# PEER decoder trunk: whole-row normalisation on VectorE, and fourteen gathered rows per layer on TensorE

## The chip, the cores and the metric

The kernel runs on one core of one Trainium2 chip. Times are device microseconds (us) of one launch. In the rows PE is TensorE (PEld its weight loads), DVE is VectorE, ACT is ScalarE, POOL is GpSimd and SP is SyncE. A queue's name with a q behind it (SPq) is its DMA issue.

## The reference

Two layers over 256 tokens of width 2048, in float32. Layer 0 mixes tokens by sliding-window attention, layer 1 by differential attention; each is followed by a PEER block, where every token fetches 128 of 16384 experts.

```python
for i in range(DEPTH):                                  # DEPTH = 2
    mix = sliding_window_gqa(...) if i == 0 else differential_attention(...)
    x = layer_norm(ALPHA * x + mix, ln1_g[i], ln1_b[i])
    x = layer_norm(ALPHA * x + peer_ffn(x, peer_w_q[i], peer_subkeys[i], peer_u[i], peer_v[i]),
                   ln2_g[i], ln2_b[i])

# peer_ffn: product-key routing gives e (128 experts per token) and gates g, then
act = gelu(sum_d(u[e] * x))                             # 128 rows of u per token
out = sum_e((g * act)[e] * v[e])                        # 128 rows of v per token
```

## The kernel before

The 256 tokens are two blocks, t = 0 and t = 1, of 128 tokens on 128 partitions; `xt[:, t, :]` holds block t. Every engine has its own instruction list, written out in program order, and the engines meet at semaphores. A layer goes through these stages.

**Projections** (36 weight chunks in layer 0, 64 in layer 1, each in two halves of 128x1024). SyncE streams a half into `raw`. ScalarE rounds it to `w_hi` (`high_part`, L548). The remainder raw - w_hi goes to `w_lo` in two parts: GpSimd the first 512 columns (`low_part`, L448), VectorE the last 512 (L1073). TensorE multiplies hi*hi, lo*hi and hi*lo (L814 to L816), four halves in flight. Between the halves the attention steps are woven in: VectorE adds the bias (`bias`, L1131 on), ScalarE takes exponentials, VectorE divides (`norm`, L1153 to L1164), TensorE transposes (`turn`, L909) and multiplies by the values (`values`).

**First normalisation** (`layer_norm`, L1085). VectorE aggregates the statistics of both blocks, ScalarE takes the roots, then VectorE normalises columns 0 to 1343 of each block in two instructions (L1100, L1102), while ScalarE (`centre`) and GpSimd (`norm_share`, L456 and L459) do columns 1344 to 2047. TensorE turns each block (`transpose_x`, L793), ScalarE and VectorE split it into `xT_hi` and `xT_lo`, and TensorE waits for all eight banks of both before it goes on with the query weights.

**Dots.** GpSimd gathers 256 rows of `peer_u` per partition (L468), VectorE takes a dot product of each (L1281) and does the routing between them.

**Spread and first rows.** For the half of the width from column 1024 on, all experts go through TensorE: the weights are spread out into a dense [expert, token] array by products of one-hot matrices, 16 batches per block of 8 tokens. The batches of t = 0 run beside the dots. In those of t = 1 VectorE makes one of the one-hots (`weighted_hots`, L1311), ScalarE the other, TensorE multiplies (L980), ScalarE moves the result. For columns 0 to 1023 GpSimd gathers the rows of `peer_v` (L486) and VectorE adds each, weighted, to a sum in PSUM (`add_rows`, L1325). VectorE does four rows behind each batch's one-hots, so 64 of the 256 rows lie here. The first 56 rows go round eight slots (`vring`, `vblk`), the later ones round four.

**Experts.** TensorE runs over all 128 blocks of `peer_v` (`all_experts`, L995), which SyncE streams into `vblk`; VectorE meanwhile adds the other 192 rows.

**End of the layer.** `add_half` adds the sums to the residual and takes statistics; the second normalisation is as the first, and both blocks are turned for the next layer, or written out.

Of the kernel before, what the change touches and what calls it, by code (L numbers as in the profile page):

```python
# [27 lines left out]
def decoder_trunk(nc, x, a_w_qkv, a_sinks, a_w_o, b_w_qkv, b_lambda_q1, b_lambda_k1, b_lambda_q2, b_lambda_k2,  # L28
# [22 lines left out]
    POOL_KK = 1  # L51


    POOL_FROM = 1344
# [33 lines left out]
    VWIDE, NWIDE = 2 * VRING, 56  # L88
    assert NWIDE % VWIDE == 0
# [63 lines left out]
    with ExitStack() as ctx:  # L153
# [99 lines left out]
        lo_pool = sem("lo_pool")  # L253
        lo_dve = sem("lo_dve")
# [31 lines left out]
        ln_recip = sem("ln_recip")  # L286
        ln_scaled = sem("ln_scaled")
        ln_done = sem("ln_done")
        ln_pool = sem("ln_pool")
        pool_step = sem("pool_step")  # L290
# [8 lines left out]
        vslot_free = sem("vslot_free")  # L299
        vblk_in = [sem(f"vblk_in{r}") for r in range(VRING)]  # L300
# [32 lines left out]
        def x_bank(n, t):  # L333


            return 4 * (t if n % 2 == 0 else 1 - t)
# [22 lines left out]

        def vslot_clear(l, j):  # L360

            earlier = j - (VWIDE if j < NWIDE + VRING else VRING)
            return l * JOBS + VWIDE + max(earlier + 1, 0)
# [4 lines left out]
        def _(sp):  # L368
# [3 lines left out]
            for l in range(DEPTH):  # L372
                for i, (name, col, q, _g) in enumerate(STREAM[l]):
                    src = W[name, l].rearrange("(q k p) n -> q p k n", p=P, k=KK)[q]
                    for half in range(2):
                        h = 2 * (C0[l] + i) + half
                        if h >= SLOTS:

                            if is_split(h - SLOTS):
                                sp.wait_ge(hi_done, splits(h - SLOTS + 1))  # L380
                                sp.wait_ge(lo_pool, splits(h - SLOTS + 1))
                                sp.wait_ge(lo_dve, splits(h - SLOTS + 1))
# [15 lines left out]
                sp.wait_ge(vslot_free, l * JOBS + NWIDE + VWIDE)  # L398
# [16 lines left out]
        def _(pool):  # L415
# [21 lines left out]
            steps = [0]  # L437

            def low_part(l, i, half):

                h = 2 * (C0[l] + i) + half
                share = POOL_KK
                pool.wait_ge(hi_done, splits(h + 1))
                if h >= SLOTS:

                    pool.wait_ge(w_used, h - SLOTS + 1)
                r = h % SLOTS
                pool.tensor_tensor(w_lo[:, r, 0:share, :], raw[:, r, 0:share, :],  # L448
                                   w_hi[:, r, 0:share, :].bitcast(F32), ALU.subtract).then_inc(lo_pool, 1)

            def norm_share(n, t, gb):

                pool.wait_ge(ln_scaled, n + 1)
                pool.wait_ge(gb_in, 32 * (n // T + 1))
                xs = xt[:, t, POOL_FROM:D]
                pool.tensor_tensor(xs, xs, gb[:, 0, POOL_FROM:D], ALU.mult).then_inc(pool_step, 1)  # L456
                steps[0] += 1
                pool.wait_ge(pool_step, steps[0])
                pool.tensor_tensor(xs, xs, gb[:, 1, POOL_FROM:D], ALU.add).then_inc(ln_pool, 1)  # L459

# [12 lines left out]
            def gather_v(l, t, n, it=0):  # L473
# [4 lines left out]
                for r in range(RING):  # L478
# [5 lines left out]
                    pool.wait_ge(vslot_free, it * (2 * RING) + vslot_clear(l, j))  # L484
# [7 lines left out]
            for l in range(DEPTH):  # L492
# [7 lines left out]

                for i in range(1 if l else 0, WQ_SLOT[l] + CH):
                    low_part(l, i, 0)
                    low_part(l, i, 1)
                    if i == WQ_SLOT[l]:
                        for t in range(T):
                            norm_share(2 * T * l + t, t, gb1)
# [18 lines left out]
                for t in range(T):  # L525
                    norm_share(2 * T * l + T + t, t, gb2)
                if l + 1 < DEPTH:

                    low_part(l + 1, 0, 0)
                    low_part(l + 1, 0, 1)  # L530

        @block.scalar
        def _(a):
# [28 lines left out]

            def centre(n):

                t = n % T
                a.wait_ge(ln_recip, n + 1)
                xs = xt[:, t, POOL_FROM:D]
                a.activation(xs, xs, ACT.Identity, bias=mv[:, t, 4:5], scale=mv[:, t, 3:4]
                             ).then_inc(ln_scaled, 1)
# [874 lines left out]
```

## Time and profile before

| | us |
|---|---|
| median of 3 runs (lowest, highest) | 3512.21 (3510.34, 3512.95) |
| the profiled execution | 3501.12 |
| its span, first to last instruction | 3499.3 |
| DVE busy | 2620.9 (75%) |
| PE busy | 2221.7 (63%) |
| POOL busy | 1892.5 (54%) |
| ACT busy | 890.2 (25%) |

Layer 0 ends about 1681.7 us into the span, layer 1 repeats the same stages with a longer attention part. Shares over the whole span say little here, since every stage has its own limit: the stages are read one by one.

### The profile page before, as it was taken

How to read it: one execution, taken by the hardware profiler on the slowest of the kernel's cores; microseconds unless marked ns; L12 is line 12 of the kernel's file. 1: busy time of each engine (PE TensorE's matmuls, PEld its weight loads, DVE VectorE, ACT ScalarE, POOL GpSimd, SP SyncE). 2: the span in 40 equal slices, each digit the busy share in tenths (PEclk: the TensorE clock that was granted, in tenths of full speed). 3: DMA queues.
4: the chain of work that ended last, by engine and by line, in shares of the span. 5: the costliest groups of instructions: out<-in, count | busy, mean ns of one | idle time of the engine just before them, and what ended most of it. 6: DMA issues, size and time to landing. Idle time of an engine off the chain costs nothing.

```text
span 3499.3 us, 38344 instructions
## 1 busy us (share of the span) xinstructions
PE 2221.7 (63%) x11644; PEld 1973.9 (56%) x11644; DVE 2620.9 (75%) x3726; ACT 890.2 (25%) x1977; POOL 1892.5 (54%) x1334
## 2 busy tenths in 40 slices
PE   7888990013203699997899998970013104799995
PEld 7767880013103688886888877860013104788884
DVE  3754899999999755556466655899999999655556
ACT  3543000039504300000445532000059306200000
POOL 4335676666786443343644444676666785344443
PEclk9999995555555799998899999995555555799997
DMA  6344998999999899998544453998999998999996
GB/s 213 109 127 126 359 407 342 386 384 386 398 422 326 315 373 361 370 385 324 179 151 151 134 162 117 405 403 358 381 382 387 399 421 298 327 376 374 374 382 243
DMA packets 260471, 1094.89 MB, mean 313 GB/s; under 512 B 25728, under 2 KB 26368, under 8 KB 193280
## 3 DMA queue, kind: packets, MB, share of 16 engines
q0 software_dynamic: 147456, 805.37, 58.8%
q1 hardware_dynamic: 110880, 283.15, 23.6%
q10 hardware_dynamic: 2016, 4.93, 0.4%
q8 instruction: 56, 0.92, 0.1%
q14 instruction: 63, 0.52, 0.0%
HBM read 1090.73 MB, written 2.10 MB: 312 GB/s over the span
## 4 chain that ended last, share of the span: by engine, by line
DVE 45%; DMA 23%; PE 16%; issue 8%; POOL 5%; ACT 2%; POOLq 0%; DVEq 0%; SPq 0%; ACTq 0%
DVE ring L1281 24%; DMA vring<-in_peer_v_dram,idxs 19%; DVE ps L1325 7%; PE ps L814 5%; PE ps L815 5%; PE ps L816 5%; DMA ring<-in_peer_u_dram,idx 4%; POOL ring L468 3%; DVE onehot L1311 2%; ACT prob L619 1%; DVE topi L1216 1%; DVE pos L1216 1%; POOL vring L486 1%; ACT w_hi L548 1%; DVE top L1213 1%
## 5 line engine op out<-in xcount | busy, mean ns | idle before, releaser
L468 POOL DMA_INDIRECT ring<-in_peer_u_dram,idx x512 | 984.8, 1923 | 464.5 <-issue 210.6
L1281 DVE CUSTOM_DVE_ANT_0 ring<-ring,xt 128x2048 f32<-128x2048 f32 x512 | 1144.8, 2287 | 48.5 <-DMA ring<-in_peer_u_dram,idx 46.8
L1325 DVE SCALAR_TENSOR_TENSOR ps<-vring,act,ps 128x1024 f32<-128x1024 f32 x456 | 587.6, 1289 | 412.7 <-DMA vring<-in_peer_v_dram,idxs 402.7
L995 PE MATMUL ps<-spread,vblk 128*128 (+1 forms) x4096 | 888.5, 380 | 1.4 <-ACT spread L695 1.4
L995 PEld LDWEIGHTS ps<-spread,vblk 128*128 128x128 f32 x4096 | 780.9, 191 | 108.8 <-ACT spread L695 1.9
L486 POOL DMA_INDIRECT vring<-in_peer_v_dram,idxs x456 | 438.1, 961 | 611.8 <-DVE ps L1325 520.0
L448 POOL TENSOR_TENSOR w_lo<-raw,w_hi 128x512 fp32r<-128x512 f32 x216 | 353.9, 1643 | 423.1 <-ACT w_hi L548 403.3
L968 PE MATMUL ps<-ident,pickf 128*128 128x128 f32 x8 | 2.8, 449 | 773.5 <-DVE act L1299 773.5
L980 PE MATMUL ps<-onehot 128*128 128x128 f32 x1024 | 237.3, 425 | 330.0 <-ACT spread L695 201.1
L968 PEld LDWEIGHTS ps<-ident,pickf 128*128 128x128 f32 x8 | 1.2, 204 | 774.3 <-DVE act L1299 774.3
L980 PEld LDWEIGHTS ps<-onehot 128*128 128x128 f32 x1024 | 220.3, 327 | 347.6 <-ACT onehot L688 227.3
L1073 DVE TENSOR_TENSOR w_lo<-raw,w_hi 128x512 fp32r<-128x512 f32 x216 | 166.7, 778 | 307.6 <-ACT w_hi L548 307.1
L548 ACT CAST w_hi<-raw 128x1024 fp32r<-128x1024 f32 x216 | 224.9, 1046 | 246.4 <-PE ps L816 225.8
L814 PE MATMUL ps<-xT_hi,w_hi 128*128 128x256 f32 x928 | 270.6, 292 | 16.2 <-DVE w_lo L1073 13.2
L815 PE MATMUL ps<-xT_lo,w_hi 128*128 128x256 f32 x928 | 265.2, 286 | 0.0
L816 PE MATMUL ps<-xT_hi,w_lo 128*128 128x256 f32 x928 | 265.0, 286 | 0.0
L674 ACT ACTIVATE onehot<-iota_keys,pickT 128x128 f32<-128x128 f32 x768 | 231.3, 392 | 0.1
L771 ACT COPY vout<-ps 128x512 f32<-128x512 f32 x8 | 4.1, 600 | 888.7 <-PE ps L995 888.7
L835 PE MATMUL ps<-xT_hi,raw 128*128 128x256 f32 x768 | 228.4, 379 | 0.0
L835 PE MATMUL ps<-xT_lo,raw 128*128 128x256 f32 x768 | 228.4, 379 | 0.0
L814 PEld LDWEIGHTS ps<-xT_hi,w_hi 128*128 128x128 f32 x928 | 180.6, 195 | 23.1 <-issue 17.8
L815 PEld LDWEIGHTS ps<-xT_lo,w_hi 128*128 128x128 f32 x928 | 181.0, 195 | 0.1
(159 smaller groups left out, 2859.7 us busy)
## 6 DMA issues: line engine op xcount, KB each, us to landing
vblk<-in_peer_v_dram SPq DMA_DIRECT2D x256, 512.0 KB, 6.6
raw<-in_b_w_qkv_dram SPq DMA_DIRECT2D x96, 512.0 KB, 3.7
raw<-in_peer_w_q_dram SPq DMA_DIRECT2D x64, 512.0 KB, 10.1
raw<-in_a_w_qkv_dram SPq DMA_DIRECT2D x40, 512.0 KB, 3.8
raw<-in_a_w_o_dram SPq DMA_DIRECT2D x32, 512.0 KB, 3.8
raw<-in_b_w_o_dram SPq DMA_DIRECT2D x32, 512.0 KB, 4.1
ring<-in_peer_u_dram,idx POOLq DMA_INDIRECT x512, 10.0
vring<-in_peer_v_dram,idxs POOLq DMA_INDIRECT x456, 6.9
```

The source lines that it names most:

```text
L448: pool.tensor_tensor(w_lo[:, r, 0:share, :], raw[:, r, 0:share, :], w_hi[:, r, 0:share, :].bitcast(F32), ALU.subtract).then_inc(lo_pool, 1)
L468: pool.indirect_dma_start(out=ring[:, r, :], out_offset=None, in_=peer_u.rearrange("l e d -> (l e) d"), in_offset=bass.IndirectOffsetOnAxi ...
L486: pool.indirect_dma_start(out=vslot(j), out_offset=None, in_=peer_v.rearrange("l e (h d) -> (l e h) d", d=VG), in_offset=bass.IndirectOffs ...
L548: a.copy(w_hi[:, h % SLOTS], raw[:, h % SLOTS]).then_inc(hi_done, 1)
L814: pe.matmul(out_ap, s_hi, m_hi, start=start, stop=False, skip_group_check=True)
L815: pe.matmul(out_ap, s_hi, m_lo, start=False, stop=False, skip_group_check=True)
L816: return pe.matmul(out_ap, s_lo, m_hi, start=False, stop=stop, skip_group_check=True)
L835: last = pe.matmul(ps[:, lo + b // 2, (b % 2) * 256:(b % 2) * 256 + 256], raw[:, r, kk, b * P:(b + 1) * P], x_[:, k, :].bitcast(F32), star ...
L980: last = pe.matmul(ps[:, 4 + half, q * P:(q + 1) * P], onehot[:, buf, 0, 4 * half + q, :], onehot[:, buf, 1, 4 * half + q, :], start=True, ...
L995: last = pe.matmul(ps[:, c // 2, (c % 2) * T * P:(c % 2 + 1) * T * P], vblk[:, r, c * P:(c + 1) * P], spread[:, :, at_, :], start=first an ...
L1281: v.tensor_tensor_reduce(ring[:, r, :], ring[:, r, :], xt[:, t, :], 1.0, 0.0, ALU.mult, ALU.add, act[:, t, col:col + 1]).then_inc(slot_fre ...
L1325: v.scalar_tensor_tensor(out=acc, in0=vslot(j), scalar=act[:, t, bass.ds(it * stride + col + r, 1)], in1=acc, op0=ALU.mult, op1=ALU.add).t ...
```

## The change

Three things change.

1. GpSimd no longer does arithmetic on weights or on `xt`. `low_part` is one VectorE instruction of 128x1024; `layer_norm` is called for one block at a time and works on whole rows of 2048 columns, with no part for ScalarE or GpSimd beyond the root. The first of its two large instructions no longer waits for the root. After `transpose_x` TensorE no longer waits for all banks: the chunk that reads bank q waits for that bank of block 1. Block 0 is turned in banks 0 to 3 every time (`x_bank`).
2. Of the first 56 `peer_v` rows of a layer every fourth (14) is added by TensorE: ScalarE makes a diagonal matrix of the row's weights (`make_diag`, in the space of `cand`, four of them), TensorE multiplies it with the gathered row (two products of 512 columns) into banks 0 and 1 behind each spread batch of t = 1, and VectorE merges that sum into `xt` once, after batch 14. The loops of t = 1 on TensorE and ScalarE are written out.
3. At the end of the layer VectorE stops four rows short of block 1's last, finishes and normalises block 0, and then does the last four rows and block 1.

```diff
-            eng.wait_ge(ln_pool, n + 1)
-            return 4 * (t if n % 2 == 0 else 1 - t)
+            return 4 * t
...
+        def on_pe(j):
+            return j < NWIDE and j % VRING == VRING - 1
...
-                pe.wait_ge(xT_top, (n + 1) * 4 * T)
-                pe.wait_ge(xT_rest, (n + 1) * 4 * T)
...
+                if half == 0 and g in (0, QKV[l] + 4):
+                    turned_x = ((2 * l + (g > 0)) * T + 1) * 4 + q + 1
+                    pe.wait_ge(xT_top, turned_x)
+                    pe.wait_ge(xT_rest, turned_x)
...
+                for b in range(TB):
+                    batch(b % 2, b // 2)
+                    if b < PE_ROWS:
+                        row = VRING * b + VRING - 1
+                        pe.wait_ge(diag_ready, l * PE_ROWS + b + 1)
+                        pe.wait_ge(*vslot_in(l, row))
+                        for h in range(VG // GROUP):
+                            last = pe.matmul(ps[:, h, :], diag(b), vslot(row)[:, h * GROUP:(h + 1) * GROUP],
+                                             start=b == 0, stop=b == PE_ROWS - 1)
+                        last.then_inc(pe_slot_free, 1)
...
+                def make_diag(b):
+                    if b < PE_ROWS:
+                        col = VRING * b + VRING - 1
+                        if b >= 4:
+                            a.wait_ge(pe_slot_free, l * PE_ROWS + b - 3)
+                        a.mul(diag(b), ident[:], act[:, 0, col:col + 1]).then_inc(diag_ready, 1)
...
                 pe.wait_ge(spread_moved, 2 * TB * T * (l + 1) + 2)
+                pe.wait_ge(pe_rows_merged, l + 1)
...
-                v.tensor_tensor(w_lo[:, r, POOL_KK:HK, :], raw[:, r, POOL_KK:HK, :],
-                                w_hi[:, r, POOL_KK:HK, :].bitcast(F32), ALU.subtract).then_inc(lo_dve, 1)
+                v.tensor_tensor(w_lo[:, r], raw[:, r], w_hi[:, r].bitcast(F32), ALU.subtract).then_inc(lo_done, 1)
...
+                    if b == PE_ROWS:
+                        v.wait_ge(pe_slot_free, pe_rows(l, NWIDE))
+                        xs = xt[:, 0, 0:VG]
+                        v.scalar_tensor_tensor(out=xs, in0=xs, scalar=ALPHA,
+                                               in1=ps[:, 0:2, :].rearrange("p b n -> p (b n)"), op0=ALU.mult,
+                                               op1=ALU.add).then_inc(pe_rows_merged, 1)
```

DVE's list in layer 0, in one attention step (`norm`, then the next `bias`), before:

```order
L1073 TENSOR_TENSOR w_lo<-raw,w_hi 128x512 x2
L1153 TENSOR_TENSOR rd<-rs,sk 128x4
L1154 RECIPROCAL rd<-rd 128x4
L1156 TENSOR_SCALAR prob<-prob,rd 128x128 x4
L1174 TENSOR_TENSOR oT_lo<-ps,oT_hi 128x2x128
```

The same place now:

```order
L1073 TENSOR_TENSOR w_lo<-raw,w_hi 128x1024 x2
L1148 TENSOR_TENSOR rd<-rs,sk 128x4
L1149 RECIPROCAL rd<-rd 128x4
L1151 TENSOR_SCALAR prob<-prob,rd 128x128 x4
L1169 TENSOR_TENSOR oT_lo<-ps,oT_hi 128x2x128
```

The order is the same; the remainder of a half has twice the columns, and nothing of GpSimd's runs beside it.

PE's list at the spread of t = 1 in layer 0, before (`onehot` holds the one-hot matrices, the branch rows close a loop over two batches):

```order
L968 MATMUL ps<-ident,act 128x128
L971 UNCONDITIONAL_BRANCH
L971 ISA
L976 ISA
L980 MATMUL ps<-onehot 128x128 x4
L976 REGISTER_ALU
L980 MATMUL ps<-onehot 128x128 x4
```

The same place now (`cand` holds the diagonals):

```order
L950 MATMUL ps<-ident,act 128x128
L963 MATMUL ps<-onehot 128x128 x8
L980 MATMUL ps<-vring,cand 128x512 x2
L963 MATMUL ps<-onehot 128x128 x8
L980 MATMUL ps<-vblk,cand 128x512 x2
```

Behind each of the first 14 batches stand two wide products with a gathered row.

DVE's list at the end of layer 0, before:

```order
L1334 SCALAR_TENSOR_TENSOR xt<-xt,ps 128x1024
L1341 BN_STATS stats<-xt 128x6 x2
L1334 SCALAR_TENSOR_TENSOR xt<-xt,ps 128x1024
L1341 BN_STATS stats<-xt 128x6 x2
L1334 SCALAR_TENSOR_TENSOR xt<-xt,ps 128x1024
L1341 BN_STATS stats<-xt 128x6 x2
L1089 BN_AGGR mv<-stats 128x2
```

The same place now:

```order
L1322 SCALAR_TENSOR_TENSOR ps<-vring,act,ps 128x1024 x4
L1332 SCALAR_TENSOR_TENSOR xt<-xt,ps 128x1024
L1339 BN_STATS stats<-xt 128x6 x2
L1088 BN_AGGR mv<-stats 128x2
L1089 TENSOR_SCALAR mv<-mv 128x1
L1093 SCALAR_TENSOR_TENSOR xt<-xt,mv,gb_77 128x2048
L1096 RECIPROCAL mv<-mv 128x1
L1097 SCALAR_TENSOR_TENSOR xt<-xt,mv,gb_77 128x2048
L1322 SCALAR_TENSOR_TENSOR ps<-vring,act,ps 128x1024 x4
L1332 SCALAR_TENSOR_TENSOR xt<-xt,ps 128x1024
```

Block 0's second half and its whole normalisation now stand ahead of the last four row additions and of block 1's.

## Rows read from the trace of the kernel before

**Rows 1.** The page: the chain that ended last, by engine.
```profile
DVE 45%; DMA 23%; PE 16%; issue 8%; POOL 5%; ACT 2%; POOLq 0%; DVEq 0%; SPq 0%; ACTq 0%
```

**Rows 2.** Busy time by stretch: projections 0, spread of t = 1, experts, projections 1.
```profile
core 0: us, PE busy (x) PEld busy (x) DVE busy (x) ACT busy (x) POOL busy (x), PEclk, DMA share, GB/s
23.57:300.80 277.23, 252.18 (x1665) 217.62 (x1666) 150.91 (x342) 124.09 (x265) 115.20 (x70) 0.97 0.49 153
1079.40:1194.20 114.80, 59.21 (x256) 54.82 (x256) 111.24 (x190) 74.38 (x176) 56.13 (x66) 0.60 0.85 288
1194.20:1638.70 444.50, 444.41 (x2048) 390.52 (x2048) 244.22 (x191) 0.01 (x1) 180.01 (x210) 1.00 0.98 370
1682.00:2118.00 436.00, 407.89 (x2602) 366.34 (x2601) 240.01 (x413) 199.17 (x324) 208.32 (x127) 0.96 0.52 163
```

**Rows 3.** Waits of PE in the projections: two of layer 0, one of layer 1.
```profile
PE ps L909 <- ACT pT L634: 8.5, 6, 1.6
PE ps L930 <- DVE oT_lo L1174: 6.5, 6, 1.6
...
PE ps L909 <- DVE prob L1164: 16.9, 6, 5.4
```

**Rows 4.** Durations by line (ns, min/median/max), and one group's mean, on DVE.
```profile
L1153 DVE TENSOR_TENSOR rd<-rs,sk x16: 1219/1240/1262, 81.9 to 232.7; 128x4 f32<-128x4 f32 x16
...
L1073 DVE TENSOR_TENSOR w_lo<-raw,w_hi x216: 676/692/1782, 22.1 to 2154.6; 128x512 fp32r<-128x512 f32 x108
...
L1161 DVE TENSOR_SCALAR prob<-prob,rd x32: 274/345/1348, 1761.3 to 2034.5; 128x128 f32<-128x128 f32 x16, 128x256 f32<-128x256 f32 x16
...
L1139 DVE TENSOR_TENSOR mx<-mx,sink 128x4 f32<-128x4 f32 x16 | 3.4, 210 | 0.5
```

**Rows 5.** Timeline (start us, us) of the first normalisation and restart, layer 0.
```profile
305.62 1.61 DVE L1100 SCALAR_TENSOR_TENSOR xt<-xt,mv,gb 128x1344 f32<-128x1344 f32 x1
307.26 2.90 DVE L1102 SCALAR_TENSOR_TENSOR xt<-xt,mv,gb 128x1344 f32<-128x1344 f32 x1
...
319.48 0.69 DVE L1082 TENSOR_TENSOR xT_lo<-ps,xT_hi 128x512 fp32r<-128x512 f32 x1 [1.03 <-ACT xT_hi L555]
...
317.74 3.65 PE L793 MATMUL ps<-ident,xt 128*128 128x128 f32 x16 [2.25 <-POOL xt L459]
322.83 0.35 PE L814 MATMUL ps<-xT_hi,w_hi 128*128 128x256 f32 x1 [1.45 <-ACT xT_hi L555]
```

**Rows 6.** Timeline of one spread batch of t = 1, layer 0.
```profile
1130.39 2.20 DVE L1311 TENSOR_SCALAR onehot<-iota_keys,pickT 128x128 f32<-128x128 f32 x8
...
1131.29 0.94 POOL L486 DMA_INDIRECT vring<-in_peer_v_dram,idxs  x1 [0.39 <-issue]
...
1131.61 3.78 PE L980 MATMUL ps<-onehot 128*128 128x128 f32 x16 [3.50 <-DVE onehot L1311]
1132.52 5.25 DVE L1325 SCALAR_TENSOR_TENSOR ps<-vblk,act,ps 128x1024 f32<-128x1024 f32 x4
...
1137.67 2.20 DVE L1311 TENSOR_SCALAR onehot<-iota_keys,pickT 128x128 f32<-128x128 f32 x8
```

**Rows 7.** Timeline of the ends of layer 0 and of layer 1.
```profile
1644.21 2.72 DVE L1325 SCALAR_TENSOR_TENSOR ps<-vring,act,ps 128x1024 f32<-128x1024 f32 x2 [0.55 <-DMA vring<-in_peer_v_dram,idxs]
...
1656.02 1.97 PE L1012 MATMUL ps<-ident,vout 128*128 128x128 f32 x8 [14.13 <-DVE xt L1334]
...
1657.32 1.22 DVE L1334 SCALAR_TENSOR_TENSOR xt<-xt,ps 128x1024 f32<-128x1024 f32 x1
1658.57 1.29 DVE L1341 BATCH_NORM_STATS2 stats<-xt 128x6 f32<-128x512 f32 x2
...
1681.70 0.35 PE L814 MATMUL ps<-xT_hi,w_hi 128*128 128x256 f32 x1 [2.45 <-DVE w_lo L1073]
...
3460.32 2.72 DVE L1325 SCALAR_TENSOR_TENSOR ps<-vring,act,ps 128x1024 f32<-128x1024 f32 x2 [1.10 <-DMA vring<-in_peer_v_dram,idxs]
...
3488.75 2.86 POOL L459 TENSOR_TENSOR xt<-xt,gb 128x704 f32<-128x704 f32 x1
```

More of the change, by code:

```diff
@@ L380, in _ @@
                                 sp.wait_ge(hi_done, splits(h - SLOTS + 1))
-                                sp.wait_ge(lo_pool, splits(h - SLOTS + 1))
-                                sp.wait_ge(lo_dve, splits(h - SLOTS + 1))
+                                sp.wait_ge(lo_done, splits(h - SLOTS + 1))
                             else:
@@ L436, in _ @@
                                pattern=[[1, 2 * P]], channel_multiplier=-1).then_inc(const_pool, 1)
[L437 to L459, printed above, removed]
             def gather_u(l, row):
@@ L729, in _ @@
                             root(2 * T * l + t)
-                        for t in range(T):
-                            centre(2 * T * l + t)
                         top_xT(2 * l + 1)
@@ L774, in _ @@
                     root(2 * T * l + T + t)
-                for t in range(T):
-                    centre(2 * T * l + T + t)
                 if l + 1 < DEPTH:
@@ L970, in spread_weights, with batch @@
                 g0 = TB * (T * l + t)
[L971 to L983 removed]
+                def batch(buf, it):
+                    for half in range(2):
+                        if half == 0:
+                            pe.wait_ge(hot2_ready, it * 2 + g0 + buf + 1)
+                        pe.wait_ge(hot1_weighed, it * 4 + 2 * (g0 + buf) + half + 1)
+                        pe.wait_ge(spread_moved, it * 4 + 2 * (g0 + buf) + half + 1)
+                        for q in range(4):
+                            last = pe.matmul(ps[:, 4 + half, q * P:(q + 1) * P],
+                                             onehot[:, buf, 0, 4 * half + q, :],
+                                             onehot[:, buf, 1, 4 * half + q, :], start=True, stop=True)
+                        last.then_inc(spread_done, 1)
@@ new lines, in spread_weights @@
+                if t == 0:
+                    with pe.Fori(0, TB // 2) as it:
+                        for buf in range(2):
+                            batch(buf, it)
+                    return
+                for b in range(TB):
+                    batch(b % 2, b // 2)
[7 more added lines that the diff above has]
+                        last.then_inc(pe_slot_free, 1)
@@ L1378, in _ @@
                 residual(l, QKV[l] + 3)
-                layer_norm(2 * T * l, gb1)
+                for t in range(T):
+                    layer_norm(2 * T * l + t, gb1)
                 rest_xT(2 * l + 1)
```

122 lines of the change are left out of this document (54 added, 68 removed).

## Prediction

> **What bounds the kernel now.** Read first the chain that ended last [rows 1]: VectorE holds 45% of it, transfers 23%, TensorE 16%, so no single engine does. Then the stretches [rows 2], since each stage has its own limit. In the projections TensorE is busy 252.2 of 277.2 us in layer 0 and 407.9 of 436.0 in layer 1: it is the bound, and what can be won there is its idle time, 25 and 28 us. In the spread of t = 1 VectorE is busy 111.2 of 114.8 us and TensorE only 59.2: VectorE is the bound. In the experts' stage TensorE is never idle (444.4 of 444.5) and the transfers take 0.98 of their time: neither VectorE's nor GpSimd's relief can shorten it. Between the stages stand the normalisations, where one block after the other passes through three engines [rows 5, 7]. The dots are not touched by the change.
>
> A cost that I need often: VectorE takes 0.69 us for 512 columns [rows 4] and 1.61 us for 1344 [rows 5], so 1.1 ns a column more. By that 1024 columns take 1.26 us and 2048 take 2.39 us (estimates).
>
> **Part 1, projections.** 200 of the 216 split halves lie here, 72 in layer 0 and 128 in layer 1. VectorE's piece of each grows from 0.69 to 1.26 us: plus 0.57. Summed, that is 41 us in layer 0 and 73 us in layer 1. Against that stands what GpSimd's subtraction does to VectorE. The 128x4 operation of L1153 takes 1.24 us all sixteen times, while another 128x4 operation, L1139, takes 0.21 [rows 4]; L1161 takes 0.35 in the median and 1.35 at worst. The long ones lie beside L448. So each attention step gets back about 1.0 us at L1153 in layer 0, and in layer 1 about as much at the same place and up to 1.0 more in the two behind it.
>
> The Trainium skill (SBUF — State Buffer, "Who interferes with whom") says that a VectorE operation with two SBUF inputs, or in a two-port mode, and a GpSimd operation hold a shared port pair in turn and the other blocks. By it every such stretched duration would vanish with GpSimd's arithmetic; L1153's 1.24 us agree with it.
>
> What does the path see? TensorE waits at ends of the attention chain: 8.5 and 6.5 us in six waits each in layer 0 (longest 1.6), 16.9 us in six in layer 1 (longest 5.4) [rows 3]. In that chain one remainder (plus 0.57) stands ahead of the division, which loses 1.0 (layer 0) to 2 us (layer 1). Net minus 0.5 to minus 1.5 us a step, 16 steps a layer, but only where TensorE really waits. I take 8 us for each layer. Bounds: all the idle time that is not the pipeline's start, about 25 and 28; on the other side a loss of 5 each, if remainders that queue behind the long steps of `bias` and `norm` come late. The work that hides the other remainders is TensorE's own three halves in flight.
>
> **Part 2, first normalisation, both layers.** Before: first large instruction at 305.62, block 1 turned from 317.74, TensorE goes on at 322.83 [rows 5]. The piece of 1344 columns takes 2.90 us instead of 1.61 when GpSimd works beside it, so a whole row without it (2.39) is shorter than that part of a row with it. Now: four instructions of 2.39 are 9.6 us, with about 0.7 for the small ones of block 1 and the reciprocals; the first starts about 1.5 earlier, as only one block's statistics and no root stand ahead of it. Block 1 is then ready at 305.6 - 1.5 + 10.3 = 314.4, 3.3 us earlier. TensorE then needs only bank 0 of block 1, which was split at 319.48 + 0.69 = 320.2 and not at 322.8: 2.6 more. Together 5.9, taken as 6 in each layer; range 4 to 8. The first three remainders of the query weights are ahead of the normalisation on VectorE, so they cover the restart.
>
> **Part 3, spread of t = 1.** A batch takes 1137.67 - 1130.39 = 7.28 us [rows 6]: 2.1 for the one-hots and 5.2 for four rows. Without the fourth row VectorE needs 7.28 - 1.31 = 5.97. The others: GpSimd four issues of 0.94 + 0.39, or 5.3, and half of a small one (0.2); ScalarE 74.4 us over 16 batches [rows 2], 4.65 each, and about 0.4 for the diagonal, 5.05. Transfers: 7.28 us at 288 GB/s are 2.1 MB, which at the 370 of the experts' stage [rows 2] need 5.7 us. TensorE is the one in doubt: a batch is 3.4 to 3.8 us for 8 products of 128 columns at a granted clock near 0.5, the 1.2 GHz level; a row adds 1024 columns, as many, so 3.4 more at that level, 1.7 at 2.4 GHz. In all 6.9 to 7.2 us at 1.2 GHz and 3.5 at 2.4. The stretch's mean clock is 0.60 with TensorE half busy, and 0.96 where it is busy 94% [rows 2]. With a load that nearly fills it at 1.2 GHz it will be granted the upper level for a good part, I expect, so VectorE stays the bound with some slips: I take 6.3 us a batch.
>
> The Trainium skill (TensorE: Matmul & The Clock Gate, Part 1) says that the clock has these two levels and follows how busy the engine has lately been. By that rule the added products pay for themselves by raising it; the two mean clocks agree in direction.
>
> 14 batches times (7.28 - 6.3) is 13.7 us. The merge costs 1.22 us (an `xt<-xt,ps` of 1024 columns, [rows 7]) ahead of batch 15's one-hots, and TensorE's experts wait for it: it is on the path. Net 12 in each layer. Bounds: 0 if TensorE paces at 7.2, and 14 x 1.31 - 1.2 = 17. Experts and the 192 later rows start earlier by the same amount. SyncE's block stream waits for TensorE's fourteenth row now, 12 us ahead of the first block's use, which covers it. GpSimd waits for the fourth slot's release by TensorE; the round of eight slots (two batches) covers that at the upper clock level.
>
> **Part 4, end of layer 0.** Take T0, the end of the addition four rows ahead of the last: 1644.21 + 2.72 = 1646.93. TensorE starts layer 1 at 1681.70, T0 + 34.8 [rows 7]. Now from T0: second half of block 0, 1.22 + 1.29 and gaps, 2.6; its normalisation 0.4 + 2.39 + 0.2 + 2.39 = 5.4 (T0 + 8.0); four rows, which landed meanwhile, 5.3 (13.3); `xt` addition 1.2, TensorE's turn of `vout` 2.0 (16.6); second half of block 1 2.6 (19.2); normalisation 5.4 (24.6). Block 0 was turned under that. Then VectorE has eight splits and a remainder, 8 x 0.65 + 1.26 = 6.5, and two small ones: T0 + 31.8. Gain 3. The first weights of layer 1 are requested when block 1's first half is added, at T0 + 14.6, 5 us later than before; ScalarE can round them after its last root (T0 + 20), VectorE needs them at T0 + 30. I cost that at nothing, and at up to 3 if they are late.
>
> **Part 5, end of layer 1.** T0 = 3460.32 + 2.72 = 3463.04; block 1 was ready at 3488.75 + 2.86 = 3491.61, T0 + 28.6, and the last write ended 7.7 us on, at the span's end. Now T0 + 24.6: gain 4, the write unchanged.
>
> **Sum.** 8 + 6 + 12 + 3 in layer 0, 8 + 6 + 12 + 4 in layer 1: 59 us. The profiled execution took 3501.1 (span 3499.3), so 3442; the median of the runs lies 11 us above it, 3512.2, and the forecast for the median is 3453.
>
> **Rivals.**
> (a) TensorE paces the spread. It is at 1.2 GHz through most of it now; if it stays, batches take 7.2 and Part 3 brings 0: 3453 + 24 = 3477. For it: a half-busy engine has not been granted more than 0.60 on average. Against: the load doubles.
> (b) The projections win nothing, since the longer remainder eats what the division gets back: 3453 + 16 = 3469. For it: 114 us of added work. Against: VectorE is busy only 54% there.
> (c) They win most of TensorE's idle time, 40 of 53 us: 3453 - 24 = 3429. For it: the waits named all end on VectorE or just behind it.
> (d) Slower: VectorE's list becomes the bound of the projections and the 0.57 us land on the path of all 200 halves: 114 us, less the 43 of the other parts, 3512 + 71 = 3583. It decides once VectorE needs more than TensorE's 5.6 us per chunk; on average it has (240 + 73) / 64 = 4.9 in layer 1 even with no relief, so only in bursts.
> (e) That rows are not moved at all is excluded: the order of TensorE's list shows them.
>
> **How the numbers follow.** Forecast 0.60, (a) 0.14, (b) 0.12, (c) 0.09, (d) 0.03, something unforeseen 0.02. The range 3425 to 3492 holds the first four, and (a) with (b) together: 3493 nearly. A measurement of this kernel can tell 0.2% from no change, 7 us; faster 0.94, within 0.02, slower 0.04.
>
> **What would show it.** Right: L1148 (the old L1153) near 0.2 us; remainders of 1.2 to 1.3; the stretch of t = 1 about 13 us shorter with a clock above 0.75; batches at 6.0 to 6.5 us; TensorE restarts 6 us sooner at the query weights; the experts' stage again 444 us. Wrong: TensorE waiting for L1073 in the middle of the projections, VectorE waiting for spread batches (a), or transfers at 1.0 in the spread with VectorE waiting for them.

## The result, and the profile after

The changed kernel takes **3404.1 us** in the median of four runs (3401.8 to 3407.6), against 3511.3 for the kernel before on the same chip (four runs): a ratio of 0.9696, interval 0.968 to 0.9713. Forecast were 3453 and a range of 3425 to 3492. The sign was right; the time lies 21 us below the range. The profiled execution took 3401.76 us, its span is 3400.0 and the one before had 3499.3, so 99.3 us are there to be found in the two traces. The other 8 us of the 107 between the medians are how far each profiled execution lies from its own median: 10.2 us before and 2.3 us now.

The page: busy time of each engine, and the chain that ended last, by engine.

```profile
PE 2219.6 (65%) x11756; PEld 1944.8 (57%) x11756; DVE 2618.0 (77%) x3692; ACT 888.1 (26%) x1997; POOL 1494.7 (44%) x1102
...
DVE 46%; DMA 24%; PE 15%; issue 8%; POOL 4%; ACT 2%; DVEq 0%; POOLq 0%; SPq 0%; ACTq 0%
```

VectorE has taken over GpSimd's arithmetic (GpSimd 1892.5 to 1494.7 us) and is still not busier than before (2620.9 to 2618.0). The added work and what vanished with GpSimd's arithmetic cancel.

Busy time by stretch, in the order projections 0, spread of t = 1, experts, projections 1; they answer to [rows 2].

```profile
core 0: us, PE busy (x) PEld busy (x) DVE busy (x) ACT busy (x) POOL busy (x), PEclk, DMA share, GB/s
23.20:286.40 263.20, 250.98 (x1665) 216.58 (x1666) 163.32 (x342) 124.34 (x265) 0.00 (x0) 0.98 0.51 162
...
1059.88:1157.04 97.16, 67.53 (x313) 47.49 (x313) 94.67 (x177) 77.26 (x190) 56.18 (x67) 0.87 0.94 344
1157.04:1601.50 444.46, 444.45 (x2048) 390.56 (x2048) 244.93 (x192) 0.00 (x0) 181.15 (x212) 1.00 0.98 371
1638.48:2052.60 414.12, 401.92 (x2623) 361.89 (x2624) 262.39 (x417) 200.13 (x327) 0.00 (x0) 0.99 0.55 173
```

The windows above are round ones. The whole span, divided at the first start of the operation that opens each stage (so the projections of layer 1 are 437.8 us before and 412.5 now); T0 is the end of the addition four rows ahead of a layer's last:

| us won, layer 0 / layer 1 | predicted | measured |
|---|---|---|
| projections | 8 / 8 | 14.0 / 25.3 |
| first normalisation | 6 / 6 | 5.6 / 5.7 |
| spread of t = 1 | 12 / 12 | 17.6 / 17.5 |
| experts' stage and late rows, up to T0 | 0 / 0 | 1.9 / 1.0 |
| end of the layer, from T0 | 3 / 4 | 4.1 / 7.7 |
| dots, and the start of the kernel | 0 | -1.1 |
| sum | 59 | 99.3 |

Two terms make the miss: the projections (23 us of the 40 by which the traces differ from the forecast) and the spread (11).

TensorE's waits in the projections of layer 0, then of layer 1 (total us, times, longest), against [rows 3]:

```profile
PE ps L792 <- DVE w_lo L1073: 10.1, 1, 10.1
PE ps L792 <- DVE oT_lo L1169: 6.9, 2, 5.2
PE ps L891 <- ACT pT L605: 5.3, 6, 1.5
...
PE ps L917 <- ACT vn L577: 6.1, 1, 6.1
PE ps L891 <- DVE prob L1159: 3.2, 3, 1.1
```

The 16.9 us on `prob` in layer 1 are down to 3.2, the 8.5 us on `pT` in layer 0 to 5.3, and the 6.5 us on `oT_lo` at the value products are gone. The durations that stand for [rows 4], by line (ns, min/median/max):

```profile
L1148 DVE TENSOR_TENSOR rd<-rs,sk x16: 155/155/158, 81.4 to 219.6; 128x4 f32<-128x4 f32 x16
...
L1154 DVE TENSOR_SCALAR rd<-rd,sm x16: 228/229/231, 1717.4 to 1966.9; 128x2 f32<-128x2 f32 x16
...
L1073 DVE TENSOR_TENSOR w_lo<-raw,w_hi x216: 1214/1225/1228, 21.8 to 2080.5; 128x1024 fp32r<-128x1024 f32 x108
```

L1148, the old L1153, took 1.24 us. L1154, the old L1159, had a median of 1.05 us. Both are short now, and no remainder is longer than 1.23 us where a half as wide one had reached 1.78.

The spread of t = 1 in the timeline of VectorE, against [rows 6]:

```profile
1071.76 2.14 DVE L1306 TENSOR_SCALAR onehot<-iota_keys,pickT 128x128 f32<-128x128 f32 x8
1073.82 3.93 DVE L1322 SCALAR_TENSOR_TENSOR ps<-vring,act,ps 128x1024 f32<-128x1024 f32 x3
1077.65 2.14 DVE L1306 TENSOR_SCALAR onehot<-iota_keys,pickT 128x128 f32<-128x128 f32 x8
```

This batch takes 5.89 us (7.28 before), with nothing between VectorE's instructions: it is still the bound. Later ones take 5.96, and the mean of the first 14 is 5.94.

The first normalisation of layer 0, against [rows 5]:

```profile
289.56 2.34 DVE L1093 SCALAR_TENSOR_TENSOR xt<-xt,mv,gb 128x2048 f32<-128x2048 f32 x1
...
299.75 1.97 PE L774 MATMUL ps<-ident,xt 128*128 128x128 f32 x16 [1.61 <-DVE xt L1097]
...
302.90 0.35 PE L792 MATMUL ps<-xT_hi,w_hi 128*128 128x256 f32 x1 [1.18 <-ACT xT_hi L534]
```

A whole row of 2048 columns takes 2.34 us, the estimate was 2.39.

### The profile page after: what moved, and what is told of

Same layout as the page of the kernel before. It is cut to its first block, busy times and chain, and to the rows that moved or that the text cites. A ratio compares the mean times of both kernels' runs of the same rounds, so it can differ in the third digit from the quotient of the medians.

```text
span 3400.0 us, 37460 instructions
## 1 busy us (share of the span) xinstructions
PE 2219.6 (65%) x11756; PEld 1944.8 (57%) x11756; DVE 2618.0 (77%) x3692; ACT 888.1 (26%) x1997; POOL 1494.7 (44%) x1102
## 4 chain that ended last, share of the span: by engine, by line
DVE 46%; DMA 24%; PE 15%; issue 8%; POOL 4%; ACT 2%; DVEq 0%; POOLq 0%; SPq 0%; ACTq 0%
DVE ring L1276 25%; DMA vring<-in_peer_v_dram,idxs 19%; DVE ps L1322 6%; DMA ring<-in_peer_u_dram,idx 5%; PE ps L792 5%; PE ps L793 4%; PE ps L794 4%; POOL ring L459 3%; DVE onehot L1306 2%; ACT prob L590 1%; DVE w_lo L1073 1%; DVE topi L1211 1%; POOL vring L478 1%; DVE pos L1211 1%; DVE prob L1126 1%
## 5 line engine op out<-in xcount | busy, mean ns | idle before, releaser
L1322 DVE SCALAR_TENSOR_TENSOR ps<-vring,act,ps 128x1024 f32<-128x1024 f32 x442 | 569.7, 1289 | 404.5 <-DMA vring<-in_peer_v_dram,idxs 395.6
L1073 DVE TENSOR_TENSOR w_lo<-raw,w_hi 128x1024 fp32r<-128x1024 f32 x216 | 262.9, 1224 | 235.2 <-ACT w_hi L527 235.0
L963 PE MATMUL ps<-onehot 128*128 128x128 f32 x1024 | 200.3, 374 | 276.6 <-ACT spread L666 201.4
L963 PEld LDWEIGHTS ps<-onehot 128*128 128x128 f32 x1024 | 185.7, 278 | 308.8 <-ACT onehot L659 227.3
L792 PE MATMUL ps<-xT_hi,w_hi 128*128 128x256 f32 x928 | 268.9, 290 | 15.2 <-DVE w_lo L1073 12.8
L794 PEld LDWEIGHTS ps<-xT_hi,w_lo 128*128 128x128 f32 x928 | 179.0, 193 | 0.0
## 6 DMA issues: line engine op xcount, KB each, us to landing
raw<-in_peer_w_q_dram SPq DMA_DIRECT2D x64, 512.0 KB, 10.2
```

The lines of the kernel that those rows point to most:

```text
L792: pe.matmul(out_ap, s_hi, m_hi, start=start, stop=False, skip_group_check=True)
L794: return pe.matmul(out_ap, s_lo, m_hi, start=False, stop=stop, skip_group_check=True)
L963: last = pe.matmul(ps[:, 4 + half, q * P:(q + 1) * P], onehot[:, buf, 0, 4 * half + q, :], onehot[:, buf, 1, 4 * half + q, :], start=True, ...
L1073: v.tensor_tensor(w_lo[:, r], raw[:, r], w_hi[:, r].bitcast(F32), ALU.subtract).then_inc(lo_done, 1)
L1322: v.scalar_tensor_tensor(out=acc, in0=vslot(j), scalar=act[:, t, bass.ds(it * stride + col + r, 1)], in1=acc, op0=ALU.mult, op1=ALU.add).t ...
```

## Experiments

The projections first, as they hold most of the miss. Theory A: GpSimd's subtraction held VectorE's instructions in the attention chain, and the whole gain of the projections comes from its absence. Rival B: it comes from the normalisation or the order that the changed kernel also has. Rival C: it comes from one instruction and one semaphore a half instead of two, whatever GpSimd does.

**lo_whole**: the kernel before with this one edit (and the semaphore that goes with it).

```diff
-                v.tensor_tensor(w_lo[:, r, POOL_KK:HK, :], raw[:, r, POOL_KK:HK, :],
-                                w_hi[:, r, POOL_KK:HK, :].bitcast(F32), ALU.subtract).then_inc(lo_dve, 1)
+                v.tensor_tensor(w_lo[:, r], raw[:, r], w_hi[:, r].bitcast(F32), ALU.subtract).then_inc(lo_done, 1)
...
-                    low_part(l, i, 0)
-                    low_part(l, i, 1)
```

> The kernel before with one part of the change: VectorE makes the whole remainder of each weight half, GpSimd none; normalisation, row additions and all orders as before. Theory A (the projections gain because GpSimd's arithmetic no longer stretches VectorE's operations and no longer stands behind ScalarE in w_lo): layer 0's stretch from the first product to the subkeys' turn falls from 277.2 to about 263 us and layer 1's from 439.4 to about 414, as in the changed kernel, and the whole is about 39 us under before (ratio 0.989), L1153 at 0.16 us. Rival B (the gain in the projections comes from other edits, such as the missing wait for all banks): at most half of it, 0.995 or more.

Median 3468.0 us, ratio 0.9875 (0.9854 to 0.9897). Its projections of layer 0 took 262.9 us, those of layer 1 413.1: the changed kernel's own values (263.2, 412.5 counted in the same way). The first normalisation (68.4 and 69.3, against 67.6 and 68.3 before) and the spread (114.3 and 114.8) won nothing. So the gain in the projections belongs to this edit alone, and B falls. The operation that had taken 1.24 us, here L1129:

```profile
L1129 DVE TENSOR_TENSOR rd<-rs,sk x16: 154/155/157, 81.4 to 219.4; 128x4 f32<-128x4 f32 x16
```

**decoy_read** and **decoy_write**: the changed kernel, in which GpSimd does again one operation of 128x512 for each half of the attention's weights, released as the old subtraction was, with a result that nobody uses. `decoy` waits as `low_part` did; only VectorE's routing, long after, waits for the last. The two differ in one line: one reads SBUF (on-chip memory), the other only writes it.

```diff
+                for n in range(2 if l else 0, 2 * WQ_SLOT[l]):
+                    decoy(l, n)
...
+                pool.tensor_tensor(flat, both, both, ALU.subtract).then_inc(decoy_done, 1)
```

```diff
+                pool.memset(flat, 0.0).then_inc(decoy_done, 1)
```

> The changed kernel, with GpSimd again busy in the projections at the moments and for the length of before: a 128x512 subtraction per half whose inputs are the mask in SBUF and whose result goes to an unused tile; nobody waits for it. Theory A1 (VectorE's operations are held up while a GpSimd operation that reads SBUF runs): L1148 goes back from 0.16 to about 1.2 us, and the projections lose most of what they won, over 30 of the 39 us, or more, since 1.22 us remainders can now be held too. Rival A2 (what counted was that TensorE waited for GpSimd's 1.6 us piece): durations of VectorE may stretch, but the time stays within 10 us of the changed kernel.

> As decoy_read, but GpSimd's operation only writes (a memset of 128x512), it reads nothing. If it is the reading side that holds VectorE's two-input operations, L1148 stays at 0.16 us and the time within 5 us of the changed kernel; if any GpSimd operation holds VectorE, it behaves as decoy_read.

decoy_read: 3455.4 us, ratio 0.985 (0.9827 to 0.9872), 51 us more than the changed kernel, with nobody waiting for the decoy in the projections. They took 281.1 us in layer 0 (17.9 more) and 443.4 in layer 1 (30.9 more). That is 48.8 us, more than the 39.3 won. GpSimd is about as busy there as it was (120.5 us in layer 0, 115.2 before), but the whole remainder can now be held up too. decoy_write: 3408.3 us, ratio 0.971 (0.968 to 0.974), and 266.6 and 413.1 us. The same line of VectorE and the decoy of GpSimd, in the reading kernel and then in the writing one:

```profile
L1165 DVE TENSOR_TENSOR rd<-rs,sk x16: 998/1000/1002, 82.2 to 237.1; 128x4 f32<-128x4 f32 x16
...
L465 POOL TENSOR_TENSOR cand<-mask x198: 1038/2078/3255, 13.1 to 2091.8; 128x512 f32<-128x512 f32 x198
```

```profile
L1165 DVE TENSOR_TENSOR rd<-rs,sk x16: 154/156/157, 81.1 to 221.5; 128x4 f32<-128x4 f32 x16
...
L465 POOL MEMSET cand<- x198: 524/526/692, 13.0 to 2043.9; 128x512 f32 x198
...
L1168 DVE TENSOR_SCALAR prob<-prob,rd x64: 277/333/704, 81.5 to 223.1; 128x128 f32<-128x128 f32 x32, 128x256 f32<-128x256 f32 x32
```

The loss comes back with GpSimd's subtraction alone. That settles A and, since the decoy leaves the single instruction and semaphore as they are, C falls too. TensorE's longest list of waits in the reading kernel, layer 1, is the old one again:

```profile
PE ps L908 <- DVE prob L1176: 18.8, 7, 5.7
```

Whether reading is what matters is a second question, and L1165 doesn't answer it. The memset is short (0.53 us), and in the trace of the writing kernel it has ended 0.59 us before L1165 starts, all 16 times; the subtraction is still running there. So the time of 3408.3 us doesn't tell reading from length either. Operations that do run beside the memset answer it. About 150 of the 216 remainders (two inputs in SBUF) overlap one. And seven of the eight operations of L1211, which have two inputs in SBUF as well, start 0.16 to 0.18 us into a GpSimd operation in either kernel. Reading kernel first, then the writing one:

```profile
L1090 DVE TENSOR_TENSOR w_lo<-raw,w_hi x216: 1208/1226/2064, 22.4 to 2130.8; 128x1024 fp32r<-128x1024 f32 x108
L1211 DVE TENSOR_TENSOR orow<-orow,subg x8: 693/1428/1434, 1770.9 to 2035.0; 128x512 f32<-128x512 f32 x8
```

```profile
L1090 DVE TENSOR_TENSOR w_lo<-raw,w_hi x216: 1212/1226/1228, 22.1 to 2082.9; 128x1024 fp32r<-128x1024 f32 x108
L1211 DVE TENSOR_TENSOR orow<-orow,subg x8: 691/693/694, 1751.9 to 1986.8; 128x512 f32<-128x512 f32 x8
```

Beside the memset none is lengthened. Beside the subtraction those seven and 24 of the remainders are. The `tensor_scalar` of L1168 is held by the memset too, up to 0.70 us.

Next, the spread. Theory: VectorE is the bound, and each row taken from it gives its 1.3 us. Rivals: TensorE's faster clock is what shortens the batch, or TensorE is near its limit.

**no_pe_rows**: the changed kernel with all rows on VectorE again.

```diff
         def on_pe(j):
-            return j < NWIDE and j % VRING == VRING - 1
+            return False
```

> The changed kernel with all rows added by VectorE again: no diagonals, no row products, no merge; loops still written out. Theory (the 35 us that the two spread stretches lost are VectorE's fourth row): a batch goes back to 7.2 to 7.3 us, the stretch from 97.2 to about 115 us in each layer, the whole 33 to 37 us above the changed kernel, and the mean granted clock there from 0.87 back to about 0.6. Rival (written-out loops or the earlier layer start made the stretch short): under 15 us above.

**filler**: the same, but TensorE does its two wide products behind each batch, with a row of `xt` in place of the gathered one; their sum is not used.

```diff
-                            last = pe.matmul(ps[:, h, :], diag(b), vslot(row)[:, h * GROUP:(h + 1) * GROUP],
+                            last = pe.matmul(ps[:, h, :], diag(b), xt[:, 0, h * GROUP:(h + 1) * GROUP],
```

> The changed kernel, but VectorE adds all rows again, while TensorE still does the 14 pairs of 512-column products per layer, with a row of xt in place of the gathered row (their sum is not used). It tells TensorE's load from VectorE's relief. Theory (VectorE sets the batch, TensorE's clock only must not be in the way): the stretch takes 114 to 116 us as with all rows on VectorE, although the mean granted clock is again 0.8 or more. Rival (the higher clock itself shortened the stretch): clearly under 110 us.

**rows_twice**: the changed kernel with TensorE's products of each row done twice, so those rows count double in the sum.

```diff
+                        for again in range(2):
+                            for h in range(VG // GROUP):
+                                last = pe.matmul(ps[:, h, :], diag(b), vslot(row)[:, h * GROUP:(h + 1) * GROUP],
```

> The changed kernel with each row's pair of products done twice (the sum of those rows is doubled). TensorE then needs per batch about 1.75 + 3.5 = 5.2 us at 2.4 GHz, and 10.4 at 1.2 GHz, against VectorE's 5.9. Theory (a load that nearly fills TensorE is granted the upper level): clock above 0.95 in the stretch, 98 to 102 us, the whole within 10 us of the changed kernel. Rival (TensorE paces from time to time at the lower level): stretch over 110 us, the whole 30 us or more above it.

no_pe_rows took 3440.6 us (ratio 0.9799, 0.9779 to 0.982), filler 3450.7 in its one run, rows_twice 3407.7 (two runs, 0.9714, 0.9696 to 0.9732). Layer 0's spread in each, in that order:

```profile
1060.00:1175.00 115.00, 58.72 (x259) 54.65 (x257) 111.08 (x190) 74.21 (x176) 56.83 (x67) 0.60 0.85 285
```

```profile
1062.00:1177.00 115.00, 75.28 (x318) 54.11 (x319) 111.00 (x184) 76.11 (x183) 55.20 (x66) 0.81 0.85 289
```

```profile
1059.00:1156.00 97.00, 83.38 (x368) 53.45 (x368) 92.88 (x176) 77.97 (x191) 56.41 (x66) 0.93 0.93 341
```

Counted from the first one-hots to the first experts' product, the stretch is 114.7 us with the rows back on VectorE. With the filler it is 114.8 at a clock of 0.81: a faster clock alone gives nothing. With TensorE's row load doubled it is 97.0, as in the changed kernel: TensorE, busy 83 of 97 us, is not the limit even then. (Expected were 98 to 102 us and a clock above 0.95; it is 0.93.) What shortens the stretch is the work taken off VectorE. Filler took 10 us more than no_pe_rows in all, and in the two traces these 10 us lie between the first experts' product and T0, a stretch that differs even between two traces of the unedited changed kernel by up to 5.8 us (447.9 and 453.8 in layer 1).

**two_rows**: two rows of every four go to TensorE, 28 in a layer.

```diff
         def on_pe(j):
-            return j < NWIDE and j % VRING == VRING - 1
+            return j < NWIDE and j % VRING >= VRING - 2
...
+                    for m in range(2 * b, 2 * b + 2) if b < PE_BATCHES else ():
```

> The changed kernel with two rows of every four on TensorE (28 per layer). VectorE's batch is 5.9 - 1.3 = 4.6 us; then GpSimd's four issues (5.0 to 5.5), ScalarE (4.65 + 0.8 = 5.45) and TensorE (5.2 at the upper level), or the transfers (5.7 at 370 GB/s) set it. Theory (the transfers are next): 5.5 to 5.9 us a batch, the stretch 0 to 5 us shorter per layer, the whole 0 to 10 us under the changed kernel. Rival (VectorE was far from the next bound): over 10 us under it.

3398.5 us (3390.8 to 3403.8), ratio 0.9693 (0.9678 to 0.9708). The stretch went from 97.2 to 91.1 us in layer 0 and to 91.3 in layer 1, a little more than the 0 to 5 us that were expected, but only a third of the 14 x 1.3 us that left VectorE. The middle of it, by windows, and VectorE's waits over all of it:

```profile
1084.00:1096.00 12.00, 12.00 (x54) 7.37 (x53) 9.56 (x22) 11.90 (x34) 8.73 (x10) 1.00 1.01 391
1096.00:1108.00 12.00, 12.00 (x63) 7.92 (x62) 10.19 (x21) 11.94 (x30) 8.70 (x10) 1.00 1.02 406
```

```profile
DVE ps L1328 <- DMA vring<-in_peer_v_dram,idxs: 6.9, 9, 1.3
DVE ps L1328 <- DMA vblk<-in_peer_v_dram,idxs: 5.8, 7, 2.8
```

VectorE has 9.56 of 12 us to do and waits for rows; transfers are at 1.01, TensorE and ScalarE are full as well. Three limits meet here, so a third row should win little; no run tried it.

Then the smaller terms, with the changed kernel itself timed again on the chip on which they ran.

**changed_again**: no edit.

> The changed kernel itself once more, so that the three others stand beside it on the same chip: 3401 to 3407 us, the stretches as in its first profile within 1 us, but for the layers' ends, where the row stream has varied by 4 us between runs of other kernels.

3404.3 us, ratio 0.97 (0.968 to 0.9719): the same as at first. The stretches agree within 1.3 us, but for the one from the first experts' product to T0 (1.6 us less in layer 0, 5.8 more in layer 1).

**all_banks**: TensorE waits for all banks after the normalisation, as before.

```diff
-                    turned_x = ((2 * l + (g > 0)) * T + 1) * 4 + q + 1
+                    turned_x = ((2 * l + (g > 0)) * T + 1) * 4 + 4
```

> The changed kernel, with TensorE waiting for all eight banks of the turned rows before the first chunk, as before. By the prediction's split of the 5.7 us that a first normalisation won, 2.6 come from this edit and 3.3 from the whole rows: 2.6 us more in each of the stretches from the subkeys' turn to the first dot, 5 us in all, nothing at a layer's start (the first remainder stands behind all splits there). Rival: VectorE's later work hides it and the time is the same.

3410.7 us, ratio 0.9709 (0.9691 to 0.9726). The first normalisation took 65.3 and 65.8 us instead of 62.0 and 62.6: the wait per bank is worth 3.3 and 3.2 us (2.6 expected), and the other 2.3 and 2.5 are left for the whole rows and the earlier first instruction, which no run takes apart.

**late_block0**: block 0 finished after block 1's last rows, as before.

```diff
-                with v.Fori(0, TB - 1) as it:
+                with v.Fori(0, TB) as it:
                     add_rows(l, 1, 0, RING, it, RING)
-                add_rows(l, 1, PICKS - RING, VRING)
+                add_half(l, 1, 0)
...
-                add_rows(l, 1, PICKS - VRING, VRING)
-                add_half(l, 1, 0)
```

> The changed kernel with the end of a layer in the order of before: all rows of block 1, its first half, then block 0's second half, then both normalisations, one block after the other in whole rows. Theory (finishing block 0 ahead of the last four rows is worth the 4.1 us of layer 0's end, and at the end of layer 1 also the shorter last write, which no longer shares the transfers with block 0's): 8 to 12 us above the changed kernel in all, and the last write ends 6 to 8 us after the last instruction of VectorE, not 4.3. Rival (whole rows without GpSimd gave it, the order gave nothing): within 3 us.

3409.0 us, ratio 0.9711 (0.969 to 0.9733), which overlaps that of changed_again: by times alone it isn't settled. In its trace, counted from T0 (the end of the addition four rows ahead of the last) to layer 1's first product, it needs 32.2 us, against 30.7 in the changed kernel and 34.8 before. At the end of layer 1 it needs 30.2 us from T0 to the span's end, against 28.5 and 36.2. So the new order gives 1.5 and 1.7 us, and the expectation of 8 to 12 in all was too high. Part of that is cover for late rows: the last four end 7.4 and 7.6 us after T0 where their additions alone take 5.3.

The run also says something on the last write. SyncE's rows for the two writes and their landing, in late_block0 and then in the kernel before:

```profile
L425 SPq DMA_DIRECT2D out_dram<-xt x2: 343/348/353, 3394.8 to 3402.5; - x2
...
DMA to landing us min/median/max: 3.9/3.9/3.9
```

```profile
L411 SPq DMA_DIRECT2D out_dram<-xt x2: 343/348/353, 3485.8 to 3491.7; - x2
...
DMA to landing us min/median/max: 3.8/3.9/3.9
```

The write takes 3.9 us to land in both. The span ends at 3406.7 in late_block0, 0.4 us later, but at 3499.3 in the kernel before, which is 3.7 us after the landing. lo_whole, which keeps GpSimd's share of the normalisation, has the same tail; no kernel without that share has it, and late_block0 has the old order, so the order isn't the cause. What fills those 3.7 us no row shows.

**first_remainder**: at a layer's start VectorE makes the first remainder between the splits of the two blocks.

```diff
-                rest_xT(2 * l)
-                for n in range(3):
+                rest_xT(2 * l, range(0, 1))
+                low_part(l, 0)
+                rest_xT(2 * l, range(1, 2))
+                for n in range(1, 3):
                     low_part(l, n)
```

> The changed kernel with the first remainder of a layer moved on VectorE ahead of the four splits of block 1, so that TensorE's missing wait for all banks can be used at a layer's start too. Theory (at a layer's start TensorE waits for that remainder behind all eight splits): TensorE starts 3 x 0.61 = 1.8 us sooner in each layer, 3.6 us in all, a ratio to the changed kernel near 0.999. Rival: the next halves come late and nothing is won.

3397.3 us (five runs, 3394.6 to 3406.1), ratio 0.9689 (0.9674 to 0.9705). TensorE starts at 21.4 instead of 23.2 us, but the projections that follow take 2.0 us more in layer 0 and 1.2 in layer 1: most of the early start is given back. Layer 1 doesn't start sooner at all in this trace (T0 + 31.0 against 30.7), since the last rows came 2.1 us late. The profiled execution is still 4.9 us shorter than the changed kernel's, but 5.4 us of difference lie between layer 0's experts and T0, where two traces of one kernel differ as much. So a gain by the edit itself is not shown.

**both**: two_rows and first_remainder together.

> two_rows and first_remainder together: spread stretches of 91 us, layer starts 1.8 and about 4 us sooner. The two gains lie in different stretches, so they should add: about 14 us under the changed kernel's span, 3388 to 3396 us, a ratio to before of 0.966 to 0.968.

3398.5 us (five runs, 3384.3 to 3401.1), ratio 0.9678 (0.9663 to 0.9693). That is the lowest ratio of the study, the profiled span is 3382.5 us (of the fastest of the five executions), and the stretch of the spread is 92.0 and 91.5. Layer 0 starts at 21.4 us and layer 1 at T0 + 29.0, 1.8 and 1.7 us sooner than in the changed kernel; about 4 had been expected for the second. The ratio is in the expected band, the median is 2.5 us above the expected 3388 to 3396. The interval still overlaps with that of changed_again (0.968 to 0.9719): its median is 6 us lower, but it is not shown to be faster.

## Why the prediction was right or wrong

**Part 1, the projections: the step that failed.** The mechanism was right and the size was not: "I take 8 us for each layer", where the runs show 14.0 and 25.3. The prediction worked out a net of 0.5 to 1.5 us a step, times 16 steps, and then cut it because TensorE visibly waited in only six of them. The busy time of VectorE's groups (total us, mean ns) shows where the terms went. Layer 1 before:

```profile
L1073 DVE TENSOR_TENSOR w_lo<-raw,w_hi 128x512 fp32r<-128x512 f32 x130 | 104.5, 811 | 171.3 <-ACT w_hi L548 170.9 <-issue 0.2
...
L1159 DVE TENSOR_SCALAR rd<-rd,sm 128x2 f32<-128x2 f32 x16 | 16.7, 1047 | 0.6
L1164 DVE SCALAR_TENSOR_TENSOR prob<-prob,rd 128x128 f32<-128x128 f32 (+1 forms) x32 | 16.0, 540 | 0.6
L1161 DVE TENSOR_SCALAR prob<-prob,rd 128x128 f32<-128x128 f32 (+1 forms) x32 | 15.6, 530 | 0.6
...
L1199 DVE TENSOR_TENSOR orow<-orow,subg 128x512 f32<-128x512 f32 x8 | 12.4, 1549 | 0.3
L1192 DVE TENSOR_TENSOR osq<-orow 128x512 f32<-128x512 f32 x8 | 8.1, 1013 | 0.3
```

and after:

```profile
L1073 DVE TENSOR_TENSOR w_lo<-raw,w_hi 128x1024 fp32r<-128x1024 f32 x130 | 158.1, 1224 | 133.7 <-ACT w_hi L527 133.6
...
L1159 DVE SCALAR_TENSOR_TENSOR prob<-prob,rd 128x128 f32<-128x128 f32 (+1 forms) x32 | 12.0, 415 | 0.6
L1156 DVE TENSOR_SCALAR prob<-prob,rd 128x128 f32<-128x128 f32 (+1 forms) x32 | 8.8, 317 | 0.6
...
L1194 DVE TENSOR_TENSOR orow<-orow,subg 128x512 f32<-128x512 f32 x8 | 5.5, 692 | 0.3
L1187 DVE TENSOR_TENSOR osq<-orow 128x512 f32<-128x512 f32 x8 | 5.5, 692 | 0.3
...
L1154 DVE TENSOR_SCALAR rd<-rd,sm 128x2 f32<-128x2 f32 x16 | 3.7, 229 | 0.6
```

Three things were mis-sized. The remainder grew by 0.41 us in layer 1, not 0.57, since its mean had been 0.81 (the prediction took the median, 0.69, where some were held to 1.78). The chain got back 13.0 us at L1159, 4.0 and 6.8 at the two scalings, and 6.9 and 2.6 at the two `orow` operations: 33.3 us or 2.1 a step, of which the prediction had 1 to 2 and none of `orow`. And if every step counts: net 2.1 - 0.4 is 1.7 us a step, and 16 of them are 27 us, near to the 25.3 measured. In layer 0 the same sum is 1.09 at L1153, 0.4 in the four scalings (22.5 to 16.1 us over 16 steps), less 0.5 for the remainder (726 to 1225 ns): 1.0 a step, 16 in all, measured 14.0. So the sums fit if nearly every step's saving arrived, and not only that of the six where a wait was listed. The reading decoy shows the cause; this sum step by step is worked out from the rows and argued, no run took the steps one at a time. In layer 1 it fits less well than it looks: of the 25.3 us only 15.9 are TensorE's idle time (28.1 to 12.2), and 9.4 are its own busy time (409.7 to 400.3), which fell as its clock rose from 0.96 to 0.99, a term that the prediction did not have. In layer 0 it is 12.8 and 1.1.

The Trainium skill (SBUF — State Buffer, "Who interferes with whom") adds to this that a VectorE operation with two SBUF inputs contends with a GpSimd operation that reads SBUF, and not with one that only writes it. By that rule the traces agree: L1211 takes 1.43 us in the median where the subtraction reads, and 0.693 beside the memset.

Of the rivals, (b) and (d) fall, and (c), 40 of 53 us for 9 chances in 100, has the size that was measured, 39.3. That is in part luck: (c) is TensorE's idle time, of which 28.7 us were won, and the rest is its busy time. (c) said 3429 with the other terms as forecast. Of the 25 us below that, 11 are the spread, 5 the ends of the layers and 3 the stretch up to T0; and some 9 lie in no stage, since the forecast put the median 11 us above the profiled execution and it is 2.3 above. Small terms took 3 us back.

**Part 2, the first normalisation: right.** 6 predicted, 5.6 and 5.7 measured. Its two parts were split a little otherwise: 3.3 for the earlier, whole rows and 2.6 for the banks predicted, 2.3 to 2.5 and 3.2 to 3.3 measured with all_banks.

**Part 3, the spread: the size was off.** "I take 6.3 us a batch"; it was 5.94 in the mean, just VectorE's own time, which the prediction had as 5.97. 14 x 1.34 less 1.2 for the merge is 17.6; measured 17.6 and 17.5, just over the upper bound of 17. The slips from TensorE that 6.3 allowed for did not come: its clock rose from 0.60 to 0.87, and rows_twice shows room left even with twice the products. Rival (a) falls with that. The clock is no gain by itself, as the filler shows.

The Trainium skill (TensorE: Matmul & The Clock Gate, Part 1) has the clock follow how busy the engine has lately been; the step from 0.60 to 0.87 with the added products agrees with that.

**Part 4, the end of layer 0: right in size,** 3 predicted and 4.1 measured. The new order gives 1.5 of it; the other 2.6 remain in late_block0, which has the whole rows without GpSimd's and ScalarE's shares.

**Part 5, the end of layer 1: a step failed.** Block 1 was ready at T0 + 24.2 (24.6 predicted), but "the write unchanged" was wrong: 7.7 us between the last operation and the span's end became 4.3. That is 3.4 of the 3.7 us missed here. late_block0 shows that the order has no part in it, and the writes land in 3.9 us either way; the tail went with GpSimd's share of the normalisation, by what mechanism stays open.

**The rest.** The experts' products take 444.4 and 444.5 us in layer 0, 444.1 and 442.3 in layer 1 (442.3 to 444.6 in all kernels), unchanged as predicted, and the dots too. Up to T0 the rows ended 1.9 and 1.0 us sooner than the stages ahead of them account for; that is within what the row stream varies from run to run, so nothing is built on it.

## What to carry to other kernels

When two engines share work by columns, add up what the slower partner does to the other's small operations before calling the split a gain: here taking 115 us of arithmetic off GpSimd in layer 0's projections cost VectorE 12 us net and made the stretch 14 shorter. In a chain of dependent small operations, work out a saving of 1 us a step for all steps of the chain too: here that sum came nearer than the one that counted only the six steps with a listed wait. What fuller use does to TensorE's clock belongs in such a sum as well. Work moved from the engine that bounds a stretch pays its full duration until another limit meets it, and a run with the load doubled shows how far that limit is.

## What was not expected of the hardware

- A VectorE operation of 128x4 took 155 ns alone, 1000 ns beside the decoy's subtraction (16 times within 4 ns) and 1240 ns beside the subtraction of the kernel before (within 43 ns): the delay is nearly the same each time.
- VectorE operations with two inputs in SBUF that ran beside GpSimd's memset were not lengthened: remainders of 128x1024 took at most 1.228 us there and up to 2.06 us beside the subtraction.
- The scalings on VectorE (`tensor_scalar`) reached 0.70 us beside the memset and 1.09 beside the subtraction, against 0.36 alone: what holds them is not the same as what holds the operations with two inputs.
- TensorE's granted clock in one and the same stretch was 0.60 with 59 us of work in 115, 0.81 with 75 in 115, 0.87 with 68 in 97 and 0.93 with 83 in 97.
- A kernel whose last arithmetic is GpSimd's ended 3.7 us after its last write had landed, and one whose last is VectorE's 0.4 us after.
